# One step for eight heads at each merge level of the first tile's delta rule

## The chip, the cores and the metric

The kernel runs on the 8 cores of one Trainium2 chip. Each core does one prompt sequence and 16 of the 128 sample sequences; nothing is exchanged between cores. The metric is the device time of the slowest core in microseconds.

## The reference, cut to what matters

Two decoder layers are computed, a gated DeltaNet mixer in the first and a pooling mixer in the second, each followed by a convolutional FFN. What matters here is the chunked delta rule of the first mixer. For each chunk and each of 8 heads it needs the inverse of a unit lower triangular matrix:

```python
kk = jnp.einsum('bhnid,bhnjd->bhnij', k, k)
lower = jnp.where(strict, beta[..., :, None] * kk * decay, 0.0)
T = triangular_solve(lower + eye, eye)             # left side, unit diagonal
U = jnp.einsum('bhnij,bhnje->bhnie', T, v * beta[..., None])
W = jnp.einsum('bhnij,bhnjd->bhnid', T, k * (beta * jnp.exp(G))[..., None])
...
v_new = U_c - jnp.einsum('bhid,bhde->bhie', W_c, S)
o = jnp.einsum('bhid,bhde->bhie', qd_c, S) + jnp.einsum('bhij,bhje->bhie', A_c, v_new)
S = S * gt_c[..., None, None] + jnp.einsum('bhid,bhie->bhde', kd_c, v_new)
```

## The kernel before, in words

The 2064 prompt columns and the 128 sample columns of a core are cut into six tiles (`TILES`); tile 0 has 272 columns, most others 384. Each engine has its own program, written out in Python, and the programs meet in semaphores. Tile 0 goes first: its projection, then its delta rule with nothing beside it but the loading and norm of tile 1, then tile 1's projection. After that each tile's delta rule is woven in small steps between another tile's FFN and mixer.

A delta rule is a list of steps. `chunk_jobs` cuts tile 0 into three chunks: job 0 with 16 columns (the meta tokens), jobs 1 and 2 with 128 each. A job has A steps, which don't need the state, and B steps, which do. `a_steps` lists the A steps: decays (g, d), transposed keys and values (k, v), products (kq, kk), the lower matrix (li), then the merge levels, then w. The inverse is built by doubling: at level a blocks of size 1 are merged to 2, at level g blocks of 64 to 128. NLEV says that a 128-column chunk has 7 levels (a to g) and a 16-column chunk 4 (a to d). Each level has a Y step (PE multiplies the lower matrix with the odd blocks of the inverse, VectorE masks the result on its way to SBUF), a T step (PE transposes the even blocks, ScalarE copies) and a B step (PE multiplies the two, ScalarE writes the merged blocks into the inverse). Each head's matmul has half as many columns as the chunk, 64 for a 128-column chunk.

MERGE = ("0", "1") splits each Y, T and B into two steps of four heads, so each uses half a PSUM bank. `merge_heads` reads the heads from the step's name: a name of two letters means all eight.

`first_schedule` orders tile 0's steps: one of job 1, one of job 2 and one of a third row, again and again. The third row is job 0's A steps, its state steps (v0, v1, S0, S1, o0, o1) and its output steps (sq, ms, rs, on, t). After that come job 1's and job 2's B steps. PE, ScalarE, VectorE and GpSimd all walk this list in order. The banks are given out in rings: job 0's A steps have bank 0, job 1's 4 and 5, job 2's 2 and 3.

The lines: Y matmuls L1809, B matmuls L1820, T matmuls L1827, w L1833; B steps v L1838 and L1844, S L1850, o L1856 and L1858, the output transposes L1864. Y's masking is L2016 on VectorE, the products' is L2005; ScalarE copies at L1916 and squares at L1961; VectorE sums the squares at L2027 and scales by them at L2034. GpSimd multiplies the lower matrix with a mask (L2091), scales the state (L2096), and issues the weight conversions (L781).

A conversion is a DMA from the float32 weights in HBM to a bf16 copy in HBM. There are 17, issued by GpSimd between the steps of tile 0's delta rule. SyncE loads the pieces of later projections from those copies and waits for all 17 before the first such load (`sp_weight`, L807). The first six pieces of tile 1's projection are loaded from float32 and don't need them. Seven slots in SBUF hold weight pieces.

Of the kernel before, what the change touches and what calls it, by code (L numbers as in the profile page):

```python
# [195 lines left out]
P_GATES = (12, 13, 14, 15) + tuple(range(12))  # L196
NLEV = {128: 7, 16: 4, 8: 3}
MERGE = ("0", "1")
DN = [(0, 0), (1, 0), (0, 1), (1, 1)] + [(dc, half) for dc in range(2, 8) for half in range(2)]
DN_END = [DN.index((dc, 1)) for dc in range(8)]  # L200
NM_SLOT = [DN_END[dc] + 3 for dc in range(6)] + [16, 17]
# [56 lines left out]
    return "_abcdefg".index(name[1])  # L258


def a_steps(L):
    n = NLEV[L]
    out = ["g0", "g1", "d0", "d1", "k", "v"] + [s + h for s in ("kq", "kk", "li") for h in "01"] + [lv("Y", 1, p) for p in MERGE]
    for lev in range(2, n + 1):
        for kind, at in (("Y", lev), ("T", lev - 1), ("B", lev)):
            if at > 1:
                out += [lv(kind, at, p) for p in MERGE]
    return out + ["w0", "w1"]


# [22 lines left out]

def first_schedule(jobs):

    a0, a1, a2 = [[("A", j, s) for s in a_steps(L)] for j, (kind, c0, L) in enumerate(jobs)]
    third = a0 + [("B", 0, s) for s in B_STATE + B_OUT]
    out = []
    for i in range(len(a1)):
        out += [a1[i], a2[i]] + third[i:i + 1]  # L300
    out += third[len(a1):] + [("B", 1, s) for s in B_STATE]
    for s, late in zip(B_STATE[0:4], B_OUT[0:4]):
        out += [("B", 2, s), ("B", 1, late)]
    return out + [("B", 1, "t"), ("B", 2, "o0"), ("B", 2, "o1")] + [("B", 2, s) for s in B_END]
# [57 lines left out]
class Program:  # L362
# [1381 lines left out]
    def pe_chunk(self, pe, k):  # L1744
        if k >= NTL:
            return
        S, b, st = self.S, self.b, TILES[k]
# [5 lines left out]
        for part, j, name in self.sched[k]:  # L1753
# [9 lines left out]
            if part == "A":  # L1763
# [15 lines left out]
                elif name in ("k", "v"):  # L1779
                    f = 8 if name == "k" else 16  # L1780
                    p = T()[:].bitcast(BF16)
                    for h in range(8):
                        i = pe.e.transpose(out=p[0:L, h1(h)], in_=QKVZ[:, f + h, c0:c0 + L], identity=self.idb[:])
                    i.then_inc(*mark(k, part, j, name))
                elif g in ("kq", "kk"):
                    f = 0 if g == "kq" else 8
                    p = T()
                    for hh, h in enumerate(hs):
                        i = mm(p[0:L, sl(hh)], lhsT=QKVZ[:, 8 + h, c0:c0 + L], rhs=QKVZ[:, f + h, c0:c0 + L], start=True, stop=True)
                    i.then_inc(*mark(k, part, j, name))  # L1790
                elif g == "li":
                    p = T()
                    pe.wait_ge(S["cdve"], k, "A", j, "-kk%d" % half)
                    for hh, h in enumerate(hs):
                        mm(p[0:L, sl(hh)], lhsT=v["M0"][0:L, sl(h)], rhs=idb, start=True, stop=False)
                        i = mm(p[0:L, sl(hh)], lhsT=idb, rhs=idb, start=False, stop=True)
                    i.then_inc(*mark(k, part, j, name))
                elif name[0] == "Y":
                    lev, heads = level_of(name), self.merge_heads(name)
                    p = T()  # L1800
                    if lev == 1:
                        pe.wait_ge(S["cact"], k, "A", j, "-li%d" % (heads[-1] // 4))
                    elif lev == 2:
                        pe.wait_ge(S["cdve"], k, "A", j, "-" + lv("Y", 1, name[2:]))
                    else:
                        pe.wait_ge(S["cact"], k, "A", j, "-" + lv("B", lev - 1, name[2:]))
                    for hh, h in enumerate(heads):
                        B = self.idb[0:L, 0:L] if lev == 1 else v["Tt"][0:L, sl(h)]
                        i = mm(p[0:L, hh * L // 2:(hh + 1) * L // 2], lhsT=v["LI"][0:L, sl(h)], rhs=blocks(B, L, lev, 1)[:, 0], start=True, stop=True)  # L1809
                    i.then_inc(*mark(k, part, j, name))  # L1810
                elif name[0] == "B":
                    lev, heads = level_of(name), self.merge_heads(name)
                    p = T()
                    if lev == 2:
                        pe.wait_ge(S["cpool"], k, j, "T1")
                    else:
                        pe.wait_ge(S["cact"], k, "A", j, "-" + lv("T", lev - 1, name[2:]))
                    pe.wait_ge(S["cdve"], k, "A", j, "-" + lv("Y", lev, name[2:]))
                    for hh, h in enumerate(heads):
                        i = mm(p[0:L, hh * L // 2:(hh + 1) * L // 2], lhsT=v["T"][0:L, sl(h)], rhs=v["Y"][0:L, h * L // 2:(h + 1) * L // 2], start=True, stop=True)  # L1820
                    i.then_inc(*mark(k, part, j, name))
                elif name[0] == "T":
                    lev, heads = level_of(name), self.merge_heads(name)
                    p = T()
                    pe.wait_ge(S["cact"], k, "A", j, "-" + lv("B", lev, name[2:]))
                    for hh, h in enumerate(heads):
                        i = mm(p[0:L, hh * L // 2:(hh + 1) * L // 2], lhsT=v["Tt"][0:L, sl(h)], rhs=blocks(self.idb[0:L, 0:L], L, lev, 0)[:, 0], start=True, stop=True)  # L1827
                    i.then_inc(*mark(k, part, j, name))
                elif g == "w":
                    p = T()  # L1830
                    pe.wait_ge(S["cact"], k, "A", j, "-" + lv("B", nlev, MERGE[-1] and "%d" % half))
                    for hh, h in enumerate(hs):
                        i = mm(p[:, sl(hh)], lhsT=v["Kw"][0:L, h1(h)], rhs=v["Tt"][0:L, sl(h)], start=True, stop=True)  # L1833
                    i.then_inc(*mark(k, part, j, name))
# [225 lines left out]
    def pool_chunk(self, pool, k):  # L2060
# [4 lines left out]
        tt = pool.e.tensor_tensor  # L2065
        pool.wait_ge(S["zd"], k, "fdx")
        pool.wait_ge(S["silu"], k, "P", 23)
        for step, (part, j, name) in enumerate(self.sched[k]):
            if k == 0 and step % 5 == 4 and step // 5 < 17:
                self.pool_convert(pool, (P_MIXED + (W_BASE["M"],))[step // 5])  # L2070
            kind, c0, L = self.jobs[k][j]
            v, W8 = self.chunk_env(k, j), 8 * L
            X = h3(v["X"][0:L, 0:W8], L)
# [5 lines left out]
                tt(out=h3(v["WQ"][:, 1, 0:W8], L), in0=b["QKVZ"][:, 0:8, c0:c0 + L], in1=h3(v["eGr"][:, 0:W8], L), op=ALU.mult).then_inc(*mark(k, j, "qd"))  # L2079
            elif name == "kk0":  # L2080
                if past:
                    pool.wait_ge(S["cact"], past[0], "A", past[1], "-" + lv("B", self.levels(*past), MERGE[-1]))
                pool.wait_ge(S["cact"], k, "A", j, "-d1")
                tt(out=h3(v["Xs"][0:L, 0:W8], L), in0=X, in1=self.cst[0:L, C_STR:C_STR + L].unsqueeze(1).to_broadcast([L, 8, L]), op=ALU.mult).then_inc(*mark(k, j, "Xs"))
            elif part == "A" and name == "k":
                if past:
                    pool.wait_ge(S["cpe"], past[0], "B", past[1], "v1")
                pool.e.tensor_copy(out=h3(v["Tt"][0:L, 0:W8], L), in_=self.idb[0:L, 0:L].unsqueeze(1).to_broadcast([L, 8, L])).then_inc(*mark(k, j, "I"))
            elif name == lv("Y", 1, MERGE[0]):
                pool.wait_ge(S["cact"], k, "A", j, "-li1")  # L2090
                tt(out=h3(v["T"][0:L, 0:W8], L), in0=h3(v["LI"][0:L, 0:W8], L), in1=self.msk[0:L, M_FIRST:M_FIRST + L].unsqueeze(1).to_broadcast([L, 8, L]), op=ALU.mult).then_inc(*mark(k, j, "T1"))  # L2091
            elif part == "B" and name == "v0":
                past = self.before(k, j)
                if past:
                    pool.wait_ge(S["cact"], past[0], "B", past[1], "S16")
                tt(out=self.S32[:], in0=self.S32[:], in1=b["gt"][:, j, :].unsqueeze(2).to_broadcast([128, 8, 128]), op=ALU.mult).then_inc(*mark(k, j, "Stmp"))  # L2096
            elif name == "vx":
                pool.wait_ge(S["cdve"], k, "B", j, "-vt")
                for r in range(4):
                    i = tt(out=b["vnx"][:, :, r, :], in0=hd(v["vn"]), in1=self.cst[:, C_M4 + r:C_M4 + r + 1].unsqueeze(1).to_broadcast([128, 8, 128]), op=ALU.mult)  # L2100
                i.then_inc(*mark(k, j, "vnx"))
            elif name[-2:] == ".0":
                s = int(name[1:-2])
                S32 = b["SS32"][s % NSS]
                pool.wait_ge(S["rec%d" % (s % NSS)], s)
                tt(out=S32, in0=S32, in1=b["gtS"][:, s, :].unsqueeze(2).to_broadcast([128, 8, 128]), op=ALU.mult).then_inc(*mark(k, j, "St%d" % s))
# [153 lines left out]
```

## Time and profile before

| | us |
|---|---|
| median of 3 runs | 2114.35 (2112.96 to 2169.96) |
| the profiled execution | 2113.69 |
| its span on core 6, the slowest | 2112.2 |
| spans of the eight cores | 2095.3 to 2112.2 |
| PE busy | 1769.7 (84%) |
| VectorE, ScalarE, GpSimd busy | 1405.3, 1153.5, 930.1 |

The profile is of one execution, shown for its slowest core. The 40-slice row of PE reads 4677877877788988998988988986999959999497: the first ten slices of 53 us, the start-up, are less busy than those behind them. Tile 0's delta rule lies from 80.6 to 180.9 us. PEclk is the granted clock as a share of 2.4 GHz. "issue" as the reason of idle time means that the engine waited for nothing that the profile shows.

### The profile page before, as it was taken

How to read it: one execution, taken by the hardware profiler on the slowest of the kernel's cores; microseconds unless marked ns; L12 is line 12 of the kernel's file. 1: busy time of each engine (PE TensorE's matmuls, PEld its weight loads, DVE VectorE, ACT ScalarE, POOL GpSimd, SP SyncE). 2: the span in 40 equal slices, each digit the busy share in tenths (PEclk: the TensorE clock that was granted, in tenths of full speed). 3: DMA queues.
4: the chain of work that ended last, by engine and by line, in shares of the span. 5: the costliest groups of instructions: out<-in, count | busy, mean ns of one | idle time of the engine just before them, and what ended most of it. 6: DMA issues, size and time to landing. Idle time of an engine off the chain costs nothing.

```text
span 2112.2 us, 46706 instructions; the slowest of 8 cores (2095.3 to 2112.2 us)
## 1 busy us (share of the span) xinstructions
PE 1769.7 (84%) x14974; PEld 1172.1 (55%) x14974; DVE 1405.3 (67%) x2541; ACT 1153.5 (55%) x2467; POOL 930.1 (44%) x1131
## 2 busy tenths in 40 slices
PE   4677877877788988998988988986999959999497
PEld 3554565545655645655645655664565635468285
DVE  3546576677457687667687767677848658567584
ACT  3445575476347477637568537556735525146172
POOL 4622554465435385435274424352423355523532
PEclk9657898999889999999999999999999969999799
DMA  9993998759998959987757779753454456985254
GB/s 186 152 111 110 171 171 133 179 113 190 177 222 188 188 155 190 181 219 197 191 167 200 174 192 206 181 175 118 145 191 158 160 160 219 312 287 187 95 184 141
DMA packets 112395, 373.67 MB, mean 177 GB/s; under 512 B 12816, under 2 KB 14992, under 8 KB 111376
## 3 DMA queue, kind: packets, MB, share of 16 engines
q1 hardware_dynamic: 83968, 272.12, 40.3%
q0 software_dynamic: 28192, 98.56, 33.2%
q8 instruction: 129, 2.11, 0.4%
q14 instruction: 106, 0.87, 0.2%
HBM read 411.39 MB, written 70.90 MB: 228 GB/s over the span
## 4 chain that ended last, share of the span: by engine, by line
PE 55%; DVE 12%; issue 11%; ACT 9%; DMA 7%; POOL 4%; DVEq 0%; SPq 0%; ACTq 0%; POOLq 0%
PE pb L986 25%; PE pb L1396 12%; DVE arena L1097 5%; PE pb L1649 3%; DMA WS<-wts 3%; PE pb L988 2%; PE pb L977 2%; PE pb L879 2%; DMA w<-WS 2%; DVE U L897 1%; PE pb L1809 1%; DVE U L1564 1%; PE pb L1820 1%; ACT arena L1034 1%; ACT arena L1309 1%
## 5 line engine op out<-in xcount | busy, mean ns | idle before, releaser
L986 PE MATMUL pb<-U,WS 128*128 128x386 bf16 (+5 forms) x5376 | 966.4, 320 | 62.9 <-DVE arena L1097 40.7
L1097 DVE SCALAR_TENSOR_TENSOR arena<-pb,vecs_sb,arena 128x384 f32<-128x384 f32 (+3 forms) x1398 | 804.8, 600 | 197.5 <-ACT arena L1309 99.6
L986 PEld LDWEIGHTS pb<-U,WS 128*128 128x128 bf16 x5376 | 512.6, 100 | 343.2 <-issue 114.9
L1309 ACT ACTIVATE arena<-pb,vecs_sb 128x384 f32<-128x384 f32 (+2 forms) x528 | 345.3, 659 | 247.8 <-PE pb L986 217.9
L1373 POOL TENSOR_TENSOR arena<-arena 128x384 bf16<-128x384 f32 (+2 forms) x264 | 241.6, 915 | 433.3 <-ACT arena L1323 377.7
L1396 PE MATMUL pb<-arena,WS 128*128 128x384 bf16 (+1 forms) x2112 | 380.0, 323 | 10.7 <-POOL arena L1373 4.8
L1916 ACT ACTIVATE arena<-pb 128x256 bf16<-128x256 f32 (+1 forms) x447 | 178.0, 421 | 235.1 <-PE pb L1827 86.5
L1396 PEld LDWEIGHTS pb<-arena,WS 128*128 128x128 bf16 x2112 | 196.3, 99 | 112.4 <-issue 16.0
L773 POOL DMA_DIRECT2D WS<-wts x182 | 105.5, 581 | 239.9 <-DVE arena L1097 73.2
L860 POOL TENSOR_TENSOR sqF<-xT 128x384 bf16<-128x384 f32 (+1 forms) x120 | 101.1, 844 | 239.1 <-DVE xT L1432 167.2
L868 ACT ACTIVATE sqF<-xT 128x384 bf16<-128x384 f32 (+1 forms) x120 | 60.0, 503 | 211.1 <-DVE xT L1432 118.2
L988 PE MATMUL pb<-U,WS 128*128 128x128 bf16 x896 | 165.4, 232 | 0.0
L1432 DVE TENSOR_TENSOR xT<-pb,xT 128x384 f32<-128x384 f32 (+1 forms) x96 | 51.6, 537 | 151.7 <-PE pb L1396 151.5
L2016 DVE TENSOR_TENSOR arena<-pb,msk 128x256 bf16<-128x256 f32 x230 | 94.2, 423 | 76.9 <-PE pb L1809 74.4
L1323 ACT ACTIVATE arena<-arena 128x384 f32<-128x384 f32 (+2 forms) x264 | 132.7, 503 | 2.2 <-DVE arena L1097 1.7
L947 POOL TENSOR_TENSOR arena<-arena 128x384 f32<-128x384 f32 (+1 forms) x90 | 86.6, 965 | 78.6 <-DVE arena L1097 71.3
L1505 POOL TENSOR_TENSOR arena<-arena 128x384 f32<-128x384 f32 (+19 forms) x128 | 102.4, 831 | 22.9 <-DVE arena L1534 19.4
L879 PE MATMUL pb<-sqF,ones_m 128*128 128x384 bf16 (+1 forms) x240 | 67.6, 343 | 42.7 <-POOL sqF L860 34.6
L1019 ACT ACTIVATE arena<-arena 128x384 bf16<-128x384 f32 (+2 forms) x144 | 70.9, 493 | 46.5 <-POOL arena L947 34.6
L988 PEld LDWEIGHTS pb<-U,WS 128*128 128x128 bf16 x896 | 93.8, 105 | 0.5
L1034 ACT ACTIVATE arena<-pb,vecs_sb 128x384 f32<-128x384 f32 (+2 forms) x144 | 82.0, 569 | 11.1 <-PE pb L986 8.8
L977 PE MATMUL pb<-U,WS 128*128 128x384 bf16 (+1 forms) x384 | 70.6, 332 | 11.3 <-DVE arena L1097 7.4
(217 smaller groups left out, 2261.9 us busy)
## 6 DMA issues: line engine op xcount, KB each, us to landing
WS<-w SPq DMA_DIRECT2D x264, 512.0 KB, 4.6
WS<-wts POOLq DMA_DIRECT2D x120, 512.0 KB, 10.1
WS<-w SPq DMA_DIRECT2D x130, 352.0 KB, 3.8
w<-WS SPq DMA_DIRECT2D x48, 512.0 KB, 8.2
WS<-wts POOLq DMA_DIRECT2D x62, 352.0 KB, 7.6
w<-WS SPq DMA_DIRECT2D x32, 352.0 KB, 6.5
w<-wts POOLq DMA_DIRECT2D x17, 512.0 KB, 20.6
xT<-xin SPq DMA_DIRECT2D x20, 384.0 KB, 9.8
```

Of the source, the lines that this page charges most:

```text
L773: pool.e.dma_start(out=self.WS[:, n % NW, 0:c], in_=self.wts[W_BASE[stage] + i, :, 0:c]).then_inc(*self.S["wp%d" % (n % NW)].mark(n))
L879: pe.e.matmul(pb[:, 0:n], lhsT=self.ones_m[:], rhs=self.sqF[:, dc, 0:n], start=(dc == 0), stop=(dc == 7)).then_inc(*S["nm"].mark(k, sg, dc))
L977: i = pe.e.matmul(pb[:, 0:n], lhsT=w[:, kc, c0:c0 + 128], rhs=xn[:, kc, 3:n + 3], start=(kc == 0), stop=(kc == 7))
L986: i = pe.e.matmul(pb[:, 0:nP + H], lhsT=w, rhs=xn[:, 0:nP + H], start=(kc == 0), stop=(kc == 7), skip_group_check=st.last)
L988: i = pe.e.matmul(groups(pb, nP + H, 16, H)[:, :, H:], lhsT=w, rhs=S8(xn[:, nP + H:nP + H + 128]), start=False, stop=(kc == 7), skip_group ...
L1034: act.e.activation(out=acc, in_=pb[:, 3:3 + st.wide(3)], func=AF.Copy, scale=self.vcol("gcw", 72 + fc)).then_inc(*S["aff"].mark(k, "P", fc))
L1097: return dve.e.scalar_tensor_tensor(out=acc, in0=pb[:, tap:tap + n], scalar=w, in1=acc, op0=ALU.mult, op1=ALU.add)
L1309: act.e.activation(out=self.acc(k, sg, s), in_=pb[:, 2:2 + st.wide(2)], func=AF.Identity, bias=self.vcol(fcb, fc), scale=self.vcol(fcw, 2 ...
L1323: act.e.activation(out=self.gate(k, sg, i), in_=self.acc(k, sg, 2 * i), func=AF.Silu).then_inc(*S["silu"].mark(k, sg, i))
L1373: ins = pool.e.tensor_tensor(out=h[:, 0:st.nP], in0=sa[:, 0:st.nP], in1=acc[:, 0:st.nP], op=ALU.mult)
L1396: ins = pe.e.matmul(pb[:, 0:n], lhsT=w[:, j, :], rhs=b["hT"][:, i, 0:n], start=(i == 0), stop=(i == 21))
L1916: cp = lambda out, in_, sc=1.0: act.e.activation(out=out, in_=in_, func=AF.Copy, scale=sc)
```

## The change

Tile 0's A steps are listed with MERGE_FIRST = ("",), so each Y, T and B is one step for eight heads, which fills one PSUM bank. Later tiles keep the halves. The list of tile 0 shrinks from 172 to 127 steps: 32 instead of 50 for each 128-column job, 23 instead of 32 for the 16-column job. Waits on a merge step take its new name. GpSimd issues a conversion every len//20 steps, which is 6 here, where it was every 5.

```diff
+MERGE_FIRST = ("",)
...
-def a_steps(L):
+def a_steps(L, merge=MERGE):
     n = NLEV[L]
-    out = [...] + [lv("Y", 1, p) for p in MERGE]
+    out = [...] + [lv("Y", 1, p) for p in merge]
     for lev in range(2, n + 1):
         for kind, at in (("Y", lev), ("T", lev - 1), ("B", lev)):
             if at > 1:
-                out += [lv(kind, at, p) for p in MERGE]
+                out += [lv(kind, at, p) for p in merge]
     return out + ["w0", "w1"]
...
-    a0, a1, a2 = [[("A", j, s) for s in a_steps(L)] for j, (kind, c0, L) in enumerate(jobs)]
+    a0, a1, a2 = [[("A", j, s) for s in a_steps(L, MERGE_FIRST)] for j, (kind, c0, L) in enumerate(jobs)]
...
-                    pe.wait_ge(S["cact"], k, "A", j, "-" + lv("B", nlev, MERGE[-1] and "%d" % half))
+                    pe.wait_ge(S["cact"], k, "A", j, "-" + lv("B", nlev, "%d" % half if k else ""))
...
+        pace = len(self.sched[k]) // 20
         for step, (part, j, name) in enumerate(self.sched[k]):
-            if k == 0 and step % 5 == 4 and step // 5 < 17:
-                self.pool_convert(pool, (P_MIXED + (W_BASE["M"],))[step // 5])
+            if k == 0 and step % pace == pace - 1 and step // pace < 17:
+                self.pool_convert(pool, (P_MIXED + (W_BASE["M"],))[step // pace])
...
-                    pool.wait_ge(S["cact"], past[0], "A", past[1], "-" + lv("B", self.levels(*past), MERGE[-1]))
+                    pool.wait_ge(S["cact"], past[0], "A", past[1], "-" + lv("B", self.levels(*past), MERGE[-1] if past[0] else ""))
...
-            elif name == lv("Y", 1, MERGE[0]):
+            elif name == lv("Y", 1, MERGE[0] if k else ""):
```

## Rows read from the trace of the kernel before

**Rows 1.** Busy time by stretch, core 6: us, PE, PEld, DVE, ACT, POOL, PEclk, DMA.
```profile
108.60:155.30 46.70, 32.19 (x444) 24.68 (x442) 19.79 (x51) 20.59 (x69) 13.39 (x16) 0.57 0.99 110
155.30:180.90 25.60, 10.74 (x99) 8.86 (x98) 11.10 (x17) 7.05 (x15) 1.90 (x1) 0.57 0.34 54
180.90:234.00 53.10, 47.18 (x336) 28.41 (x335) 34.68 (x64) 41.56 (x93) 29.64 (x43) 0.92 0.65 155
```

**Rows 2.** Timeline of PE: start us, us, engine, line, operation, count, idle before.
```profile
119.33 0.22 PE L1827 MATMUL pb<-idb,xT 16*16 16x8 bf16 x3 [0.51 <-issue]
...
127.84 0.25 PE L1833 MATMUL pb<-xT,U 16*128 16x16 bf16 x4
133.52 0.61 PE L1809 MATMUL pb<-arena 128*128 128x64 bf16 x8 [5.43 <-issue]
...
142.76 1.03 PE L1827 MATMUL pb<-idb,arena 128*128 128x64 bf16 x16
147.40 1.01 PE L1820 MATMUL pb<-arena 128*128 128x64 bf16 x16 [3.60 <-issue]
...
150.43 0.35 PE L1864 MATMUL pb<-idb,arena 16*128 16x16 bf16 x8 [1.39 <-DVE arena L2034]
...
152.53 1.19 PE L1820 MATMUL pb<-arena 128*128 128x64 bf16 x16
...
155.28 0.62 PE L1838 MATMUL pb<-arena 128*128 128x128 bf16 x4
...
158.33 0.33 PE L1856 MATMUL pb<-S,arena 128*128 128x128 bf16 x3 [0.43 <-DVE S L2024]
161.90 0.29 PE L1856 MATMUL pb<-S,arena 128*128 128x128 bf16 x1 [3.24 <-issue]
```

**Rows 3.** ScalarE by line and shape, 104 to 156 us: busy, mean ns, idle.
```profile
L1916 ACT ACTIVATE arena<-pb 128x256 bf16<-128x256 f32 x44 | 14.5, 379 | 15.4 <-PE pb L1827 7.9 <-PE pb L1820 7.0
L1916 ACT ACTIVATE arena<-pb 128x512 bf16<-128x512 f32 x8 | 4.5, 600 | 16.4 <-PE pb L1796 16.4
...
L1916 ACT ACTIVATE S<-S 128x1024 bf16<-128x1024 f32 x1 | 1.1, 1056 | 3.2 <-PE pb L1858 3.2
L1961 ACT ACTIVATE arena<-pb 16x512 bf16<-16x512 f32 x2 | 1.0, 570 | 0.0
```

**Rows 4.** VectorE by line and shape, the same stretch.
```profile
L2016 DVE TENSOR_TENSOR arena<-pb,msk 128x256 bf16<-128x256 f32 x28 | 10.7, 420 | 19.4 <-PE pb L1809 19.0
...
L2005 DVE TENSOR_TENSOR arena<-pb,arena 128x512 bf16<-128x512 f32 x3 | 1.9, 669 | 0.0
...
L2034 DVE TENSOR_TENSOR arena<-pb,arena 16x512 bf16<-16x512 f32 x2 | 1.3, 674 | 1.4 <-ACT arena L1967 1.4
L2027 DVE TENSOR_REDUCE arena<-arena 16x8 f32<-16x1024 bf16 x1 | 1.2, 1207 | 3.1 <-ACT arena L1961 3.1
```

**Rows 5.** Timeline of PE on core 1: the same stops.
```profile
122.26 0.22 PE L1827 MATMUL pb<-idb,xT 16*16 16x8 bf16 x3 [3.21 <-issue]
...
135.29 0.61 PE L1809 MATMUL pb<-arena 128*128 128x64 bf16 x8 [4.06 <-issue]
...
149.44 1.01 PE L1820 MATMUL pb<-arena 128*128 128x64 bf16 x16 [3.88 <-issue]
```

**Rows 6.** Timeline of POOL.
```profile
80.06 1.04 POOL L781 DMA_DIRECT2D w<-wts  x2
...
97.42 0.54 POOL L781 DMA_DIRECT2D w<-wts  x1
...
113.83 4.36 POOL L781 DMA_DIRECT2D w<-wts  x9
...
144.41 1.90 POOL L2096 TENSOR_TENSOR S<-S,arena 128x1024 f32<-128x1024 f32 x1 [24.29 <-ACT arena L1916]
```

**Rows 7.** Timeline of SyncE: its loads of bf16 weights.
```profile
166.56 31.76 SPq L807 DMA_DIRECT2D WS<-w  x7
```

**Rows 8.** Instructions on the PSUM banks, first 260 us: first and last start.
```profile
L977 PE MATMUL pb<-U,WS x128: 277/324/524, 28.6 to 224.4; 128*128 128x272 bf16 x64, 128*128 128x384 bf16 x64
```

More of the change, by code:

```diff
@@ L258, in level_of @@
     return "_abcdefg".index(name[1])
-def a_steps(L):
+def a_steps(L, merge=MERGE):
     n = NLEV[L]
-    out = ["g0", "g1", "d0", "d1", "k", "v"] + [s + h for s in ("kq", "kk", "li") for h in "01"] + [lv("Y", 1, p) for p in MERGE]
+    out = ["g0", "g1", "d0", "d1", "k", "v"] + [s + h for s in ("kq", "kk", "li") for h in "01"] + [lv("Y", 1, p) for p in merge]
     for lev in range(2, n + 1):
```

## The prediction, as put on record before the change was run

> **What bounds the kernel now.** I read the busy time by stretch first, to find where the changed stage lies and what surrounds it, then the timeline of PE through it, then ScalarE and VectorE by shape for prices, then the other queues. The stage runs with no projection or FFN beside it, before the projection of tile 1, so what it gains or loses moves everything behind it. Its changed part is the 46.7 us from the first merge level to the first chunk's end [rows 1]. PE is busy for 32.2 us of them at a granted clock of 0.57, mostly the lower level (1.2 GHz), though its matmuls have only 64 columns.
>
> The row to look at is the idle time marked "issue" [rows 2]. PE stands for 5.43 us before 133.52, for 3.60 before 147.40 and for 3.24 before 161.90, with nothing in the trace that it waits for. Core 1 stops at the same instructions (ahead of 122.26, 135.29, 149.44) [rows 5]. The restarts on core 6 lie 14.2, 13.9 and 14.5 us apart, on core 1 13.0 and 14.2. A stop that comes at a fixed instruction, with fixed spacing, once every 115 to 123 matmuls, looks to me like the delivery of instructions while the DMA engines are full (share 0.99 in this stretch, 0.34 in the next [rows 1]). What is in the stream then cannot be executed earlier than one portion every 14 us. The Trainium skill ("Runtime: NRT & Kernel Launch", Instruction fetch mechanics) says that a sequencer fetches the next block while it executes the current one and that the crossing is mostly hidden; by it there would be no such stops and a shorter chain would be gained in full. The rows disagree with "hidden".
>
> **The change, part by part.** Each merge step of tile 0 becomes one step for eight heads. Matmuls, their sizes and the steps up to "li" stay. Half as many evictions of double width remain.
>
> *Evictions.* ScalarE: two of 256 columns at 0.379 us become one of 512 at 0.600 [rows 3]; VectorE: two at 0.420 become one at 0.669, the price of the same kind of multiply at 512 columns [rows 4]. An engine is relieved (0.16 and 0.17 us a pair), but a merge that waits for its own eviction waits 0.22 to 0.25 us longer. The Trainium skill ("Perfetto Trace Analysis", Optimizing Scalar/DVE Operations) has both sides: grouping helps a saturated engine, and where the engine isn't saturated but causes bubbles on others, splitting helps. ScalarE and VectorE are busy 20.6 and 19.8 of 46.7 us here, so by that the change would lose; that is the slower rival's mechanism.
>
> *Levels a to d, with the 16-row chunk beside.* From 119.33 to 127.84 run 5.5 kinds of step (Y, T or B for three chunks): 1.55 us each [rows 2]. Afterwards: matmuls follow one another at (1.03 - 0.61)/8 = 0.053 us, so the two large chunks take 0.86 and the small one about 0.2, and the loop from B over its copy to the next Y waits 0.3 us in two of three kinds (matmuls until their end 0.6, copy 0.6, hand-over 0.2, against 1.1 us of other chunks' matmuls). That is 1.37 us a kind, times 12: a gain of 2.1 us.
>
> *Levels e to g, with the small chunk's state steps between.* From 127.84 to 152.53 are 24.7 us, less 5.4 and 2.8 of stops (at the second, a copy would have held PE for 0.8 anyway) 16.5. Afterwards nine kinds: 18 x 8 x 0.053 = 7.6 us of merges, 4.8 of the state steps (four of eight 128-column matmuls at about twice 0.053 each, two of half that, two w steps of 0.1) and little waiting, since these fill the gaps: 12.5 us. A gain of 4.0.
>
> *The small chunk's end.* This is what gets worse. Its third row of the schedule, 34 steps, now outlasts the 32 of each large chunk (before, 43 against 50). Its transposes (150.43 today, with merges still behind them) come after the w steps and straight ahead of chunk 1's state. From the end of its output matmuls, ScalarE must do in order: the state copy 1.06, two copies of the last level 1.2, the squares 1.1 (two), four w copies 2.4, two small ones 0.5, 6.4 us with hand-overs [rows 3]. Then VectorE scales for 1.3 [rows 4] (its 1.2 us sum runs beside the w copies) and PE transposes for 0.35: chunk 1 starts 8.3 us after the last level starts. Today that is 155.28 - 152.53 = 2.75 [rows 2]. A loss of 5.5.
>
> *Stops.* The matmuls come in portions as before; a whole step saves one wait instruction in two only where no small chunk stands between, some 18 in all. So the gains of 6.1 are made while PE would be ahead of delivery. With restarts at 133.5 and 147.4 as today, the third portion begins with level g's Y. Remaining Y, output, T and output matmuls take 3.3, so the last level starts at 150.7 (a gain of 1.8 kept of 6.1), chunk 1 at 159.0, and its output matmuls end at 159.0 + 3.05 + 1.7 = 163.8; today they end about 163.3. The fourth portion is there at 161.9, ahead of its use: the third stop is covered by the longer chain. Net +0.5. Its bounds: if the first portion comes as early as PE can use it, all restarts move 1.5 us forward, -1.0; if none of today's stops recurs, the last level starts at 152.5 - 6.1 - 8.2 = 138.2, chunk 1 at 146.5, its end at 151.3, -12. I take -0.3, near the first two, since the share of 0.99 stays.
>
> *Conversions.* Before: every 5 of 172 steps, 17 of them. After: every 6 of 127. POOL doesn't follow the steps, it runs through them until it must wait. Seven are issued by 97.42, the rest in a run from 113.15, nine of them in 4.36 us [rows 6]. Afterwards six go ahead of that point and ten in the run; the last now lies behind chunk 1's scaling of the state, which waits for the small chunk's state copy (144.41 today [rows 6], about 152 then, issued at 154). SyncE waits for all and begins its loads at 166.56 [rows 7], 86.5 us after the first issue at 80.06 [rows 6], 5.1 us for each; so one less ahead leaves the DMA engines a gap of at most 5.1 us. Those are needed only by the seventh piece of the next projection, whose 16 pieces run from 180.9 to 224.4 [rows 1, 8]: after 6/16 of 43.5, at 197. Cover 30 us; cost none. Loads, norms of tile 1 (VectorE, 0.6 each, in idle time) and SyncE's empty walk move in step: none.
>
> *Behind the stage*, chunk 1 and 2's 25.6 us [rows 1] keep their order. Their third stop is counted above. Everything after is the same program, shifted.
>
> **Sum.** -2.1 - 4.0 + 5.5 + (stops taking back 1.1) = +0.5 by one bound and -1.0 by the near other; -0.3 taken. The profiled execution took 2113.69 us (span 2112.2 plus 1.5); so 2113.4. The median of the runs is 2114.35, 0.7 above.
>
> **Rivals.** *Delivery speeds up* (20%): with a gap among the conversions and a wider rhythm, the DMA engines leave room and the stops shrink. For it: the share falls once the queue is empty. Against: ten are still issued in one run. Price down to -12: 2102; typically half, 2107.
> *The bubbles win* (25%): the place is the wait ahead of the small chunk's transposes. If the gains ahead of it all go into delivery and longer waits per level, chunk 1 starts at 152.5 + 8.3 = 160.8 instead of 155.3, and 3.2 us of it hide in the third stop: +2.3; with no stop to hide it, +5.5. It decides once chunk 1 starts after 161.9 - 3.05 = 158.9. 2116 to 2119.
> *The clock* (5%): denser steps could bring PE to 2.4 GHz; the 64-column matmuls would go at about half of 0.053 us, 272 of them saving at most 7, of which latency leaves 3: 2110.
> *Conversions late* (3%): the projection starved after its sixth piece; decides only if they end 30 us later; 2120.
> *The forecast* (47%): between 2111 and 2116.
>
> **Numbers.** Predicted 2113.4. Undisturbed executions differ by some 0.3%, 6 us, so the range goes from half of the fast rival, 2106, to the slow one's end, 2120. What a measurement of this kernel tells from no change is 2%, 42 us, more than half the merge stage: within 2% 0.97, faster 0.015, slower 0.015.
>
> **What would show it.** PE's restarts 14 us apart, with the third stop gone or under 1 us; evictions of 512 columns at 0.60 and 0.67; the small chunk's transposes behind the w steps after a PE wait of some 4 us for VectorE; tile 1's projection starting within 2 us of 180.9. Wrong if: the restarts are nearer than 12 us, the wait ahead of the transposes is under 2 us, or SyncE's loads start after 185.

## The result: 0.2% faster, and the profile after

The changed kernel takes 2110.68 us (median of 19 runs) beside 2115.93 us before (median of 19): ratio 0.9978, 95% interval 0.9968 to 0.9988, so 4.7 us less. In some executions the cores of one die have a lower granted clock and take longer; all ratios, intervals and readings of single cores here are of undisturbed executions and cores alone, so a ratio can differ a little from the quotient of two medians. The profiled execution took 2110.68 us, its slowest core is core 1 with a span of 2109.2 us, 3.0 less than before.

The stage by stretch on core 1, columns as in [rows 1]; the same three stretches:

```profile
108.60:155.30 46.70, 29.24 (x459) 23.38 (x456) 17.81 (x32) 19.77 (x45) 13.69 (x16) 0.64 1.00 112
155.30:180.90 25.60, 14.56 (x102) 10.32 (x101) 13.02 (x19) 7.42 (x15) 1.90 (x1) 0.53 0.42 67
180.90:234.00 53.10, 47.34 (x342) 29.41 (x340) 33.88 (x64) 41.35 (x94) 29.78 (x43) 0.90 0.73 165
```

VectorE has 32 instructions where it had 51, ScalarE 45 where it had 69, and each is only 0.8 to 2.0 us less busy: the evictions are half as many and each takes some 1.6 times as long (592 ns where it was 379 on ScalarE). The timeline of PE on core 1 (start, us, engine, line, shapes, count, idle time before and its releaser), beside [rows 2]; lines are one higher than before:

```profile
116.02 0.65 PE L1828 MATMUL pb<-idb,arena 128*128 128x64 bf16 x16
...
123.51 0.70 PE L1810 MATMUL pb<-arena 128*128 128x64 bf16 x9
128.66 0.56 PE L1810 MATMUL pb<-arena 128*128 128x64 bf16 x7 [4.45 <-issue]
...
137.86 0.23 PE L1810 MATMUL pb<-arena 128*128 128x64 bf16 x1
142.52 0.96 PE L1810 MATMUL pb<-arena 128*128 128x64 bf16 x15 [4.43 <-issue]
...
146.47 1.03 PE L1821 MATMUL pb<-arena 128*128 128x64 bf16 x16
...
153.43 0.35 PE L1865 MATMUL pb<-idb,arena 16*128 16x16 bf16 x8 [3.19 <-DVE arena L2035]
153.72 0.60 PE L1839 MATMUL pb<-arena 128*128 128x128 bf16 x4
...
176.28 4.30 PE L978 MATMUL pb<-U,WS 128*128 128x384 bf16 x16
```

Three things are to be seen. Two stops marked "issue" are left, ahead of 128.66 and 142.52, 13.9 us apart as before, but both some 5 us earlier than the restarts of [rows 2]. The third is gone. And the new wait stands where the small chunk's transposes are, 3.19 us for VectorE. Tile 1's projection starts at 176.28; on core 6 before it was 180.64, on core 1 181.72.

Over all eight cores, counted from each core's first merge matmul to the first matmul of tile 1's projection, the mean is 71.0 us before and 67.3 after. From there to the end it is 1925 and 1926: the whole change of time is made in this stage.

What holds VectorE back at 152.01 is ScalarE's list on core 1:

```profile
146.63 1.06 ACT L1917 ACTIVATE S<-S 128x1024 bf16<-128x1024 f32 x1 [0.39 <-PE pb L1859]
147.59 1.07 ACT L1917 ACTIVATE arena<-pb 128x512 bf16<-128x512 f32 x2
148.55 1.05 ACT L1962 ACTIVATE arena<-pb 16x512 bf16<-16x512 f32 x2
149.50 2.00 ACT L1917 ACTIVATE arena<-pb 128x512 bf16<-128x512 f32 x4
151.41 0.19 ACT L1966 ACTIVATE arena<-arena 16x8 f32<-16x8 f32 x1
151.70 0.21 ACT L1968 ACTIVATE arena<-arena 16x8 f32<-16x8 f32 x1
```

State copy, last level, squares, w, the two small ones: the order that the prediction summed, without a gap.

### The profile page after: what moved, and what is told of

It reads as the page before. It is cut to its first block, busy times and chain, and to the rows that moved or that the text cites. A ratio compares the mean times of both kernels' runs of the same rounds, so it can differ in the third digit from the quotient of the medians.

```text
span 2109.2 us, 46604 instructions; the slowest of 8 cores (2095.4 to 2109.2 us)
## 1 busy us (share of the span) xinstructions
PE 1761.4 (84%) x14974; PEld 1167.2 (55%) x14974; DVE 1403.2 (67%) x2523; ACT 1154.0 (55%) x2440; POOL 928.8 (44%) x1131
## 4 chain that ended last, share of the span: by engine, by line
PE 57%; DVE 11%; issue 11%; ACT 10%; DMA 7%; POOL 4%; DVEq 0%; ACTq 0%; SPq 0%; POOLq 0%
PE pb L987 26%; PE pb L1397 13%; DVE arena L1098 4%; PE pb L1650 3%; DMA WS<-wts 3%; PE pb L989 2%; PE pb L978 2%; PE pb L880 2%; DMA w<-WS 2%; DVE U L1565 1%; DVE U L898 1%; PE pb L1821 1%; ACT arena L1310 1%; PE pb L1810 1%; DMA cst<-consts 1%
## 5 line engine op out<-in xcount | busy, mean ns | idle before, releaser
L987 PEld LDWEIGHTS pb<-U,WS 128*128 128x128 bf16 x5376 | 511.3, 100 | 337.1 <-issue 108.6
L2017 DVE TENSOR_TENSOR arena<-pb,msk 128x256 bf16<-128x256 f32 (+1 forms) x216 | 93.0, 443 | 88.5 <-PE pb L1810 85.9
L1035 ACT ACTIVATE arena<-pb,vecs_sb 128x384 f32<-128x384 f32 (+2 forms) x144 | 82.2, 571 | 10.8 <-PE pb L987 8.1
```

The lines of the kernel that those rows point to most:

```text
L987: i = pe.e.matmul(pb[:, 0:nP + H], lhsT=w, rhs=xn[:, 0:nP + H], start=(kc == 0), stop=(kc == 7), skip_group_check=st.last)
```

## The experiments

Two theories. **Delivery**: PE's instructions come in portions, and while conversions fill the DMA engines a portion arrives late, some 8 to 16 us after PE entered the one before; the change gained because of when portions come and what they then delay. **Steps**: eight-head steps are shorter in themselves, and the stops are by the way. In the table "stage" is the mean over eight cores from the first merge matmul to tile 1's projection, "stops" the mean sum of idle times over 0.45 us marked "issue" in it, each from one profiled execution.

| kernel | stage us | stops us | ratio to before (95%) |
|---|---|---|---|
| before | 71.0 | 9.8 | 1 |
| changed | 67.3 | 7.8 | 0.9978 (0.9968 to 0.9988) |
| whole steps, every 5 | 73.5 | 13.9 | 0.9997 (0.9984 to 1.0009) |
| halves, every 6 | 69.3 | 8.5 | 0.9995 (0.9979 to 1.0012) |
| halves, conversions late | 61.1 | 0 | one execution |
| whole steps, conversions late | 59.0 | 0 | one execution |
| changed again | 68.0 | 8.8 | 0.9983 (0.9967 to 0.9999) |
| chunk 1's state early | 66.0 | 8.8 | 0.9964 (0.9949 to 0.9980) |
| at most two queued | 68.9 | 1.9 | 0.9988 (0.9975 to 1.0001) |
| every 7 | 67.6 | 7.5 | 0.9966 (0.9955 to 0.9978) |
| state early, two queued, placed | 59.9 | 1.1 | 0.9951 (0.9934 to 0.9968) |
| the same, three queued | 64.1 | 7.5 | 0.9964 (0.9951 to 0.9977) |

**The portions in the trace.** The DMA view lists a queue q8 of kind "instruction" beside the conversions' q0. Before, on core 6, it has one packet in each of the windows 131 to 132.5, 144.5 to 146 and 158.5 to 160 us (packets, MB, share of 16 engines' time):

```profile
q8 instruction: 1, 0.02, 4.5%
q8 instruction: 1, 0.02, 5.8%
q8 instruction: 1, 0.02, 7.2%
```

Each packet has 16384 bytes. They start at 131.25, 144.88 and 158.81 and take 1.08, 1.39 and 1.72 us; PE restarts at 133.52, 147.40 and 161.90, 1.1 to 1.4 us after each has landed. The same holds for every stop that the "stops" column counts: 161 stops in the ten runs that have any, and the last packet of q8 landed 0.7 to 1.6 us before each restart. So what PE waits for is seen, not only inferred from its rhythm.

**The two parts of the change, each alone.** Whole steps with the old rhythm:

```diff
-        pace = len(self.sched[k]) // 20
+        pace = 5
```

> The eight-head steps as in the changed kernel, but a conversion every 5 steps as before, so seven are issued ahead of GpSimd's wait for the first level, not six. Delivery theory (instruction portions reach PE about 14 us after it entered the one before, while conversions fill the DMA engines; the change gained since the first portion came earlier and since the third stop is covered): the stop near 120 us or a longer one near 130 comes back, tile 1's projection starts 1 to 2.5 us later than in the changed kernel, and the time is 2112 to 2114, ratio 0.998 to 0.999. Step theory (the whole steps are shorter in themselves, the rhythm is nothing): same as the changed kernel, ratio 0.9978.

And the kernel before with `step % 6 == 5` and `step // 6` in place of 5:

> The kernel before with one edit: a conversion every 6 steps, not 5, so six are issued ahead of GpSimd's wait for the first level. Delivery theory: the stops near 120 and 134 us start 1 to 3 us earlier or shrink, the third stop (about 3 us in chunk 1's output matmuls) stays, ratio 0.998 to 1.000. Step theory: no change at all, ratio 1.000, stops where they were.

Neither is told from the kernel before (0.9997, 0.9995), so the step theory, which wanted 0.9978 from the first, falls. The size in the first was missed too: its stage is 6.2 us longer than the changed kernel's, where 1 to 2.5 were expected. In the first PE now stops three times, on core 4 for 14 us (start, us, ..., idle before):

```profile
119.58 0.64 PE L1828 MATMUL pb<-idb,arena 128*128 128x64 bf16 x9 [2.02 <-issue]
132.46 0.55 PE L1810 MATMUL pb<-arena 128*128 128x64 bf16 x7 [4.56 <-issue]
149.06 0.96 PE L1810 MATMUL pb<-arena 128*128 128x64 bf16 x15 [7.17 <-issue]
```

The first of them is not in the changed kernel. With seven conversions ahead the portion isn't there; with six, the first batch of conversions ends before the run of ten begins to move data. The queues from 111.6 to 115.6 us, the changed kernel on core 1, and then the kernel before on core 6:

```profile
q8 instruction: 1, 0.02, 2.0%
q0 software_dynamic: 16, 0.00, 0.6%
```
```profile
q0 software_dynamic: 23, 0.36, 80.9%
```

In the changed kernel no conversion packet with data starts in these 4 us, and the instruction packet starts at 113.45, just as the engines come free. The 16 engines otherwise carry a data packet each. At some time 3.3 to 7.5 us after the first merge fewer than 8 such packets are under way, on all eight cores of both kernels with six ahead, and on no core of the two with seven. The first portion lands 10.3 us after the first merge before and 11.0 in whole steps every 5, but 5.6 in the changed kernel and 5.3 in halves every 6 (means of eight cores): the rhythm alone decides that. The second lands after 24.7, 24.7, 18.2 and 21.6 us: PE enters the first portion at 7.4 to 9.4 us in the changed kernel and at 10.0 to 10.6 in halves every 6, so in halves the early portion gains less, while whole steps without it reach the ends sooner and wait for longer.

**No conversions while the merges run.** In both kernels:

```diff
+            if k == 0 and (part, j, name) == ("B", 1, "v1"):
+                for p in P_MIXED + (W_BASE["M"],):
+                    self.pool_convert(pool, p)
```

> The kernel before, but all 17 conversions are issued behind GpSimd's scaling of the state for chunk 1, when the merges are all but done. Delivery theory: with the DMA engines idle PE has no stop over 0.5 us between the first level and chunk 1's start, which then takes about 46.7 - 8 = 38 us instead of 46.7. If the stops come from something else in the instruction stream they stay, 5 us near the start of level e and 3 near level f's B. The whole kernel is some 40 us slower, as the projection of tile 1 waits for the conversions.

> The changed kernel with the same late conversions. Delivery theory: no stops; first level to chunk 1's start takes as long as in the halves' version within 1 us, since my sum for the bare chains was -6.1 for the levels and +5.5 for the wait ahead of the small chunk's transposes, -0.6. Step theory: at least 3.5 us shorter than the halves' version up to chunk 1's start.

Not one stop on any core. The stretch 108.6 to 155.3 by stretch, halves and then whole steps (the DMA share, last but one, is 0.24 and 0.22):

```profile
108.60:155.30 46.70, 38.62 (x515) 29.83 (x514) 22.15 (x55) 23.92 (x75) 16.65 (x23) 0.60 0.24 27
```
```profile
108.60:155.30 46.70, 38.64 (x519) 30.32 (x516) 20.14 (x36) 22.05 (x49) 16.48 (x22) 0.54 0.22 24
```

So it is the DMA traffic that delays PE's instructions. The two also give the bare chains. Mean over the cores from the first merge matmul: the last level starts after 36.9 us in halves, after 29.6 in whole steps (mine: 6.1 less; 7.4 measured). Chunk 1's state starts 2.6 us after the last level in halves, 7.2 in whole steps (mine: 2.75 and 8.3). Net at chunk 1 -2.7 us, where I had -0.6, and at the projection -2.1. That is more than the 1 us I allowed the delivery theory and less than the 3.5 of the other.

The kernels as a whole took 2165.76 and 2152.93 us, since SyncE's loads began only at 218 to 228 us.

**The stops come at a count of instructions.**

```diff
+            if k == 0 and (part, j, name) == ("A", 1, "Ya"):
+                for _ in range(40):
+                    pe.e.wait_ge(S["iniP"].sem, 1)
```

> The changed kernel with 40 semaphore waits, all long satisfied, put into PE's stream ahead of chunk 1's first merge. If a stop comes at a fixed count of instructions, both stops move ahead by the place of 20 matmuls (each is two instructions, weight load and matmul): the first from the second matmul of chunk 2's Y at level e into level d's B, the second from chunk 1's Y at level g to level f's B. If they came from time or from the work itself, they stay at their matmuls.

On core 6 (granted clock 0.928):

```profile
127.33 0.97 PE L1824 MATMUL pb<-arena 128*128 128x64 bf16 x14
132.79 0.27 PE L1824 MATMUL pb<-arena 128*128 128x64 bf16 x2 [4.50 <-issue]
...
141.63 0.34 PE L1824 MATMUL pb<-arena 128*128 128x64 bf16 x3
142.68 0.85 PE L1824 MATMUL pb<-arena 128*128 128x64 bf16 x13 [0.71 <-issue]
```

The first stop lies between the 14th and 15th matmul of level d's B (it was behind the 9th of level e's Y): 2 + 8 + 9 = 19 matmuls earlier. The second lies behind the 3rd of level f's B (it was behind the first of level g's Y): 13 + 4 + 1 = 18. Forty instructions are the place of 18 to 20 matmuls. On all eight cores the two stops lie at these same matmuls, though the waits themselves held PE for 3.6 to 4.0 us ahead of the first merge. The Trainium skill ("Runtime: NRT & Kernel Launch", Instruction fetch mechanics) has blocks of 256 instructions, 16 KiB; 115 to 123 matmuls at two instructions each and the waits between agree with that, and so do the packets of 16384 bytes. That the crossing is "mostly hidden" doesn't hold in this stretch.

**The changed kernel again, and chunk 1's state ahead of the transposes.** The first is the changed kernel as it is.

> The changed kernel once more, so that the other runs of this group are read beside it on the same chip. Ratio to the kernel before 0.9978 again, within 0.9965 to 0.999.

```diff
-    third = a0 + [("B", 0, s) for s in B_STATE + B_OUT]
+    third = a0 + [("B", 0, s) for s in B_STATE + B_OUT[0:3]]
...
+    out += [("B", 1, "v0"), ("B", 1, "v1"), ("B", 0, "on"), ("B", 1, "S0"), ("B", 1, "S1"), ("B", 0, "t"), ("B", 1, "o0"), ("B", 1, "o1")]
```

> The changed kernel with chunk 1's v, S steps ahead of the small chunk's scaling and transposes, so PE doesn't stand 3 us ahead of them. Delivery theory: chunk 1's state starts about 3.5 us earlier, but PE then runs into the end of the next portion ahead of its arrival and the third stop is back, 1 to 3 us, in chunk 1's output matmuls; tile 1's projection starts 0 to 2 us earlier than in the changed kernel, ratio 0.997 to 0.998. Rival (the chain alone decides): the projection starts 3 us or more earlier, no stop, ratio 0.9963.

Chunk 1's state starts 3.2 us earlier (42.4 against 45.6 after the first merge), of which 2.0 arrive at the projection. The third stop did not come back, a miss: its portion had landed 1.3 to 4.6 us before PE came to it. With that and a ratio of 0.9964 the rival was right but for its 3 us. On core 0 VectorE now does the small chunk's scaling (1.26 us) ahead of chunk 1's state sums, which is where part of the 3.2 us goes. So the chain's new wait was real and cost 2 us, at the top of what I had expected.

**At most two conversions queued.**

```diff
+                if at >= 2:
+                    pool.wait_ge(S["cx%d" % (at % 2)], conv[at - 2])
                 self.pool_convert(pool, conv[at])
```

> The changed kernel, but GpSimd issues a conversion only once the last but one has landed, so at most two are queued at any time. If the length of the queue sets how late the instruction portions come, their spacing falls from 14 us to under 10 and the stops to under 1 us: the projection of tile 1 starts 4 to 7 us earlier, ratio 0.995. If what counts is that the DMA engines are busy at all, the spacing stays at 13 to 14 us and the ratio is 0.997 to 1.000, with the conversions ending up to 10 us later and still ahead of their use.

Stops fall from 8.8 to 1.9 us, restarts where there are two lie 10.6 to 10.8 apart. The stage nevertheless is 0.9 us longer than the changed kernel's, where I had it 4 to 7 shorter: GpSimd, waiting for conversions to land, is late with the state's scaling. Timeline of GpSimd and of VectorE on core 7:

```profile
159.96 0.49 POOL L783 DMA_DIRECT2D w<-wts  x1 [4.43 <-DMA w<-wts]
160.47 1.91 POOL L2107 TENSOR_TENSOR S<-S,arena 128x1024 f32<-128x1024 f32 x1
```
```profile
162.55 1.29 DVE L2031 TENSOR_TENSOR S<-pb,S 128x512 f32<-128x512 f32 x2 [6.25 <-POOL S L2107]
```

A wait put on an engine for one queue's sake held another of its jobs, and took back what the stops gave.

**Every 7 steps.** `pace = 7`:

> The changed kernel with a conversion every 7 steps: five ahead of the first level, nine in the run behind it, and the last two or three behind the state copy of chunk 1 (about 160 us). Delivery theory: the first portion comes another 1 to 5 us earlier, and the later ones on the same 14 us; the projection starts 1 to 3 us earlier than in the changed kernel, ratio 0.9965 to 0.9975; the last conversion lands near 178, still ahead of the seventh piece. Rival: the rhythm matters only through that one conversion and 7 steps give the same as 6.

The stage is 67.6 us against 68.0 of the changed kernel beside it: the rival was right that one conversion more or less ahead does no more. The first portion did land 3.1 us earlier (2.8 against 5.9 after the first merge), but the second landed at 18.7 and 18.5: it comes some time after PE has entered the first, and PE entered that no sooner (at 7.4 to 9.4 in both). The ratio is lower than that explains (0.9966 against 0.9983, intervals overlapping); what else it moved stays open.

**Both, with the conversions placed.** Chunk 1's state early, two queued, and each conversion tied to a named step so that masks and scalings of GpSimd stand ahead of it:

```diff
+CONV_AT = [("A", 0, "g1"), ("A", 0, "d1"), ("A", 0, "v"), ("A", 0, "kq1"), ("A", 0, "kk1"), ("A", 0, "Yb"), ("A", 0, "Bb"), ("A", 1, "Tb"), ("A", 1, "Yd"),
+           ("B", 0, "v1"), ("B", 0, "S0"), ("B", 0, "S1"), ("B", 0, "o0"), ("B", 1, "v1"), ("B", 1, "S0"), ("B", 2, "v1"), ("B", 2, "S0")]
```

> Chunk 1's v and S steps ahead of the small chunk's transposes, and a conversion only once the last but one has landed, but placed so that GpSimd's masks and state scalings are never behind such a wait. Delivery theory: stops under 2 us in sum as with the two-deep queue, and without its 5 us of late state scaling; with the bare chain of 57 us from the first level to tile 1's projection that gives 58 to 60 us, 8 less than the changed kernel, ratio to the kernel before 0.993 to 0.995. Rival: the early portions only move the wait, or the conversions come so late (beyond 195 us) that the projection's seventh piece waits: ratio 0.997 or more.

> The same with up to three conversions queued. Delivery time grows with the queue: stops between those of two (under 2 us in sum) and of the changed kernel (8 to 9), 3 to 5 us; ratio 0.995 to 0.997. Rival: any limit does, ratio as with two.

With two: the stage is 59.9 us, 11.1 less than before and 7.4 less than changed; 2103.77 us, ratio 0.9951. It beats both kernels. On its slowest core, 3:

```profile
138.34 0.23 PE L1819 MATMUL pb<-arena 128*128 128x64 bf16 x1
139.43 0.96 PE L1819 MATMUL pb<-arena 128*128 128x64 bf16 x15 [0.86 <-issue]
...
145.23 1.92 PE L1843 MATMUL pb<-arena 128*128 128x128 bf16 x16 [0.82 <-ACT arena L1926]
146.95 0.63 PE L1848 MATMUL pb<-arena 128*128 128x128 bf16 x4
...
171.29 4.05 PE L987 MATMUL pb<-U,WS 128*128 128x384 bf16 x12
```

Where core 1 of the changed kernel stopped for 4.43 us, this one stops for 0.86, the state follows w at once, and the projection starts at 171.29. With three queued the stops are 7.5 us, like those of the unlimited queue, where I expected 3 to 5. Only the depth of the queue differs between these two: it is worth 4.2 us of the stage, while in the whole time the intervals overlap.

## Why the prediction held, and the step that failed

The number was 2113.4 in a range of 2106 to 2120; 2110.7 is inside, and the change is within 2% as said. The direction was barely named (-0.3), and the true one is -4.7. Part of the hit is luck: beside the changed kernel the kernel before took 2115.93, not the 2113.69 that the sum started from; with that start and the measured ratio the time would have been 2109.0. And 2110.7 lies just outside the forecast's own band of 2111 to 2116.

- **What bounds the stage**: right in kind. The spacing, read as delivery of instructions under full DMA engines, was shown by the instruction packets, by taking the conversions out and by moving the stops with 40 waits. But 14 us is no constant, as "one portion every 14 us" had it: from PE's entry into the first portion to its entry into the second it was 13.0 to 15.5 us before and 8.2 to 12.7 in the changed kernel.
- **Evictions**: 0.60 and 0.69 us for 512 columns, as priced from [rows 3, 4] (0.600, 0.669).
- **Levels**: -6.1 forecast, -7.4 in the bare chains: -2.4 to the start of level e and -5.0 from there (forecast -2.1 and -4.0). The -2.1 was multiplied from 12 kinds of step, but levels a to d have nine (Y at a, Y and B at b, three each at c and d), so its price of 0.18 us a kind gives 1.6. Why the gain was larger in each part is not shown.
- **The small chunk's end**: +5.5 forecast, +4.6 in the bare chains (7.2 against 2.6). The mechanism and the list of ScalarE's work were right; four w copies back to back take 2.0 us, not 2.4. Levels and end together gave -2.7 at chunk 1 where -0.6 was summed.
- **Stops**: this step failed. It took the restarts "at 133.5 and 147.4 as today", with at most 1.5 us off. Measured from each core's first merge, the restart in level e moved from 25.9 us (mean of eight) to 19.8 (mean of the seven that stop), and core 6 had no such stop at all. The first portion had landed at 114.7 us on core 1, before PE came to it at 116; in the kernel before it landed at 118.3 on core 6 and PE entered it at 119.33. One conversion fewer ahead left the DMA engines free when it was due. I had computed that gap ("at most 5.1 us") and booked it under the conversions' landing, at no cost, and not under delivery, where it was worth most.
- **The third stop covered**: it is gone on all eight cores, but not for the reason given. The portion had landed 6.8 to 7.8 us before PE came to it, and with chunk 1's state 3.2 us earlier the stop still did not return. The earlier delivery covered it, not the longer chain.
- **Conversions**: right. SyncE's loads start at 169.84 on core 1 (166.56 on core 6 before [rows 7]), far ahead of their use.
- **The signs**: restarts 13.9 us apart on core 1, the third stop gone, the evictions and the wait ahead of the transposes (3.19 us for "some 4") came as said. The last did not: tile 1's projection was to start within 2 us of 180.9 and starts at 176.28.

Of the rivals, "delivery speeds up" had the right place: the result lies between its half, 2107, and the forecast, as the gap came but the run of ten conversions stayed. "The bubbles win" had a real bubble, 3.19 us, but the stops no longer added to it. The clock decided nothing: over the stage the mean granted clock of the eight cores is 0.59 before and 0.60 after.

The 3.7 us of the stage are thus: bare chain -2.1, stops -2.0 (9.8 to 7.8), with 0.4 of the opposite sign unexplained. The same account holds for each part alone: whole steps every 5 have -2.1 and stops +4.1 (measured +2.5), halves every 6 have stops -1.3 (measured -1.7). The effects of the two edits, +2.5 and -1.7, don't add up to the change's -3.7: the whole steps pay only where the portion comes in time.

## What to carry to other kernels

Where an engine stands for nothing that the trace shows, at the same instruction on every core and at even spacing, look at the DMA share and at the DMA packets of kind "instruction": its instructions may be late, and shortening its chain can then merely lengthen the stops. Bulk copies that nobody needs soon should, by what this kernel shows, be queued two at a time while a chain of small instructions runs, and issued from an engine in places where its own waiting work isn't held up. After merging steps, look for what moved behind them: here a small chunk's output, 3 us of waiting, of which a reordering gave back 2.

## What the runs showed of the hardware that I had not expected

PE's instructions come in DMA packets of their own queue, and bulk data packets delay them. From PE's entry into a portion to the landing of the next, over the first three portions of the stage, it took 8.5 to 15.7 us in the kernel before, 5.2 to 11.9 in the one with at most two conversions queued, and 1.4 to 4.7 in whole steps with the conversions late. PE then stood for 9.8, 1.9 and 0 us in sum. It is not the length of the queue alone: with three queued, and in the changed kernel, the second of these landings took 13.4 and 13.1 us on average and the third only 7.5 and 8.3, which stays open. And some 2 us with few data packets at the right moment moved the second restart 6 us forward.
